# Gate unit 0 ahead of the last two spatial mixes, its sample column in a branch bank

## The diff under test

Gate unit 0 is issued between the mix of block 5 and the mixes of blocks 6 and 7. Its sample column goes to column 48 of bank 4, not of bank 6. ScalarE gets one more small sigmoid, which copies that column out of bank 4 ahead of the first branch product ("g0"), and the late sigmoid over the sample columns starts at column 49. The wait on the last block's GELU moves to unit 1.

```diff
-        def proj(bufs, n, pa, scol, side=None):
+        def proj(bufs, n, pa, scol, side=None, sbank=6):
...
-                    ins = pe.matmul(ps[6][:, scol:scol + 1], lhsT=w3[:, c, :], rhs=hsT[:, c:c + 1], start=(c == 0), stop=(c == 15))
+                    ins = pe.matmul(ps[sbank][:, scol:scol + 1], lhsT=w3[:, c, :], rhs=hsT[:, c:c + 1], start=(c == 0), stop=(c == 15))
...
+        pe.wait_ge(gm_act.sem, gm_act.at((OWN - 2, "gv")))
+        proj(wbuf4, NG, 0, 48, sbank=4)
         vb_mix(OWN - 2)
         vb_mix(OWN - 1)
         for m in range(32):
             n, cb, br = NG + m, m // 2, m % 2
             if m >= 2:
                 pe.wait_ge(proj_act.sem, proj_act.at(n - 2))
-            elif m == 0:
+            elif m == 1:
                 pe.wait_ge(gm_act.sem, gm_act.at((OWN - 1, "gv")))
                 pe.wait_ge(gm_dve.sem, gm_dve.at((OWN - 1, "ob", 0)))
-            proj(wbuf4, n, 2 * br, (48 if br == 0 else 64) + cb)
+            if m >= 1:
+                proj(wbuf4, n, 2 * br, (48 if br == 0 else 64) + cb)
...
             if m == 0:
+                pe.wait_ge(gm_act.sem, gm_act.at("g0"))
                 pe.wait_ge(gm_dve.sem, gm_dve.at("oaz"))
                 pe.wait_ge(gm_dve.sem, gm_dve.at((OWN - 1, "ob", 1)))
...
             gelu_v(2 * (i % 3), 128, 16, i, i - 1 if i >= 1 else "s")
+        act.wait_ge(proj_pe.sem, proj_pe.at(NG))
+        act.activation(out=sm[:, 48:49], in_=ps[4][:, 48:49], func=AF.Sigmoid).then_inc(gm_act.sem, gm_act.up("g0"))
...
-        act.activation(out=sm[:, 48:80], in_=ps[6][:, 48:80], func=AF.Sigmoid).then_inc(proj_act.sem, proj_act.up("sm_g"))
+        act.activation(out=sm[:, 49:80], in_=ps[6][:, 49:80], func=AF.Sigmoid).then_inc(proj_act.sem, proj_act.up("sm_g"))
```

## The computation

```python
h = rmsnorm(x, norm_g) @ w_in            # split into ..., u, vb, z_b, g_a, g_b
u = jax.nn.gelu(u)
vn = layernorm(jax.nn.gelu(vb), ln_g, ln_b)            # 1024 channels, 8 groups
vc = vn.reshape(B, T // 128, 128, 8, 128)              # blocks of 128 positions
mixed = einsum('gts,bcsgd->bctgd', tril(w_s), vc) + b_s
o_b = u * mixed
y_a = (o_a * silu(z_a)) @ w_proj_a
y_b = (o_b * silu(z_b)) @ w_proj_b
mix = sigmoid(g_a) * y_a + sigmoid(g_b) * y_b          # g_a, g_b: 2048 columns each
y = rmsnorm(x + mix @ w_out, norm_f_g)
```

## The kernel as it stood

| what | value |
|---|---|
| time, median of 3 | 1671.88 us (1671.25 to 1798.8) |
| span of the profiled execution, slowest core (7) | 1671.0 us |
| spans of the 8 cores | 1658.9 to 1671.0 us |
| PE busy | 1535.6 us (92%) |
| DVE busy | 866.4 us (52%) |
| ACT busy | 765.3 us (46%) |
| mean granted TensorE clock, core 7 | 0.974 |
| PE share of the chain that ended last | 77% |

### Profiler output for the unedited kernel

The page is one execution under the profiler, slowest core; times in us unless marked ns, Lnnn a source line. Parts: engine busy times, 40 slices in busy tenths (PEclk is TensorE's granted clock), DMA queues, the critical chain, the costliest instruction groups (busy, mean ns, idle before and its releaser), DMA issues.

```text
span 1671.0 us, 29708 instructions; the slowest of 8 cores (1658.9 to 1671.0 us)
## 1 busy us (share of the span) xinstructions
PE 1535.6 (92%) x10786; PEld 755.1 (45%) x10786; DVE 866.4 (52%) x1472; ACT 765.3 (46%) x1160; POOL 157.2 (9%) x313
## 2 busy tenths in 40 slices
PE   4999998999988798898989889899899999999997
PEld 2666644444433343434435245454444444444443
DVE  3877710015778678586877979606611111111334
ACT  3766622100166787888989994373211101111112
POOL 1223221000010000000000000101011111100000
PEclk9999999999988999999999999999999999999999
DMA  8888536543213121112020112943156664343343
GB/s 204 277 252 257 162 68 98 89 72 53 40 33 64 20 39 20 39 20 39 10 46 5 20 20 42 167 128 88 23 104 127 124 117 83 66 74 57 152 160 118
DMA packets 41534, 149.30 MB, mean 89 GB/s; under 512 B 5657, under 2 KB 6188, under 8 KB 35119
## 3 DMA queue, kind: packets, MB, share of 16 engines
q0 software_dynamic: 28032, 89.68, 28.7%
q1 hardware_dynamic: 13362, 57.72, 10.6%
HBM read 192.97 MB, written 25.18 MB: 131 GB/s over the span
## 4 chain that ended last, share of the span: by engine, by line
PE 77%; DVE 7%; ACT 7%; issue 4%; DMA 3%; POOL 0%; DVEq 0%; ACTq 0%; POOLq 0%
PE psall L841 23%; PE psall L916 7%; PE psall L881 7%; PE psall L1121 7%; PE psall L705 7%; PE psall L1134 6%; DVE arena L1711 4%; PE psall L1061 3%; ACT arena L1249 3%; PE psall L987 3%; PE psall L1004 3%; PE psall L988 3%; PE psall L897 3%; ACT arena L1266 2%; DMA arena<-pool_ki,arena 2%
## 5 line engine op out<-in xcount | busy, mean ns | idle before, releaser
L841 PE MATMUL psall<-arena 128*128 128x512 bf16 x1824 | 444.8, 380 | 1.7 <-DVE arena L1485 1.2
L1711 DVE TENSOR_SCALAR_CACHE_REDUCE arena<-arena 128x512 uint8<-128x512 f32 (+7 forms) x128 | 334.3, 2611 | 14.2
L1249 ACT ACTIVATE arena<-psall 128x1024 bf16<-128x1024 f32 x288 | 284.1, 1026 | 57.6 <-PE psall L881 56.3
L916 PE MATMUL psall<-arena 128*128 128x512 bf16 x768 | 208.0, 384 | 1.9 <-ACT arena L1274 1.9
L881 PE MATMUL psall<-arena 128*128 128x512 bf16 x576 | 178.8, 396 | 29.9 <-ACT arena L1249 27.6
L1858 DVE TENSOR_TENSOR arena<-psall,arena 128x512 f32<-128x512 f32 x64 | 41.2, 686 | 280.8 <-PE psall L1122 280.8
L1266 ACT ACTIVATE arena<-psall 128x512 bf16<-128x512 f32 x288 | 169.5, 597 | 25.6 <-PE psall L988 9.3
L1354 ACT ACTIVATE arena<-psall 128x512 f32<-128x512 f32 x32 | 19.2, 599 | 304.9 <-PE psall L848 304.9
L841 PEld LDWEIGHTS psall<-arena 128*128 128x128 bf16 x1824 | 115.4, 97 | 94.5 <-issue 3.6
L705 PE MATMUL psall<-arena 128*128 128x512 bf16 x512 | 144.8, 383 | 10.7 <-ACT arena L1188 7.3
L848 PE MATMUL psall<-arena 128*128 128x1 bf16 x891 | 147.7, 166 | 0.0
(11 more groups left out here) (301 smaller groups left out, 1736.6 us busy)
## 6 DMA issues: line engine op xcount, KB each, us to landing
arena<-x_all SPq DMA_DIRECT2D x40, 1024.0 KB, 7.4
arena<-wfm POOLq DMA_DIRECT2D x80, 512.0 KB, 6.1
arena<-wout POOLq DMA_DIRECT2D x16, 512.0 KB, 6.7
y_own<-arena POOLq DMA_DIRECT2D x8, 1024.0 KB, 4.4
spill<-arena SPq DMA_DIRECT2D x24, 256.0 KB, 4.9
arena<-spill SPq DMA_DIRECT2D x3, 2048.0 KB, 17.6
knew<-arena POOLq DMA_DIRECT2D x32, 128.0 KB, 4.5
vnew<-arena POOLq DMA_DIRECT2D x32, 128.0 KB, 5.9
```

The source lines that it names most:

```text
L841: pe.matmul(ps[pa + hf][:, 0:512], lhsT=w3[:, c, :], rhs=hT3[:, c, hf * 512:(hf + 1) * 512], start=(c == 0), stop=(c == 15))
L916: pe.matmul(ps[banks[hf]][:, 0:512], lhsT=w3[:, c, :], rhs=hT3[:, c, hf * 512:(hf + 1) * 512], start=(c == 0), stop=(c == 15))
L1249: act.activation(out=Rb[n % 4], in_=psall[:, pa * 512:(pa + 2) * 512], func=AF.Relu).then_inc(idx_act.sem, idx_act.up(n))
L1711: v = done(dve.tensor_scalar(out=jnk3[:, 0:span], in0=accs[i % 2][:, 0:span], scalar1=TC[:, k:k + 1], scalar2=None, op0=ALU.is_ge, op1=ALU ...
```

## A guess before measuring

The prediction took a chain of TensorE and VectorE as the bound: the last two mixes wait for norms and additions. Branch product 0 5.3 us earlier, less a 0.2 us wait, nets 5.1: 1671.9 - 5.1 = 1666.8 us, range 1664.0 to 1670.3.

## Timing with the edit

New time over old: 0.9973, so close to no change.

With the change the kernel took 1669.43 us (median of 12 runs, from 1664.55) against 1673.07 us for the kernel before, run beside it (median of 12, from 1670.76). The ratio is 0.9973, with a 95% interval of 0.9963 to 0.9982, so it is 0.27% faster. Each median includes two runs in which the cores of one die ran markedly slower; the ratio leaves those out.

A forecast was written before the change was run, and what follows sets the result against it.

The forecast's parts named there:

- The clock's share: Gate unit 0: granted clock 0.53 in 1190 to 1195 slowed its first chunks; after, full pace, 0.457 us a chunk.
- its 5.3 us: Branch product 0, behind unit 0 and mixes 6 and 7: starts at 1198.0 instead of 1203.27, 5.3 us earlier.
- The danger that the prediction named: Short gaps around the mixes still halve the clock (2 to 4 us), late VectorE holds branch product 1: 1673 us.
- The column's sigmoid: ScalarE ahead of branch product 0: new one-column sigmoid, with the 1.28 us table load, ends near 1196.4, off the path.
- The part given back: Branch product 1: TensorE arrives at 1209.0, the first gate multiply ends at 1209.1; a wait of 0.2 us.
- The step that came out short: Whole kernel: the net 5.1 us comes off the time in full, 1671.9 - 5.1 = 1666.8 us.
- its base: Whole kernel before the change: a time of 1671.9 us, from which the gain was subtracted.

## Afterwards

### Why the prediction was right, and where its sizes were off

**The main cause.** The kernel is faster because gate unit 0, 7.3 us of TensorE's work that depends on neither mix, now fills the time in which TensorE waited for the norm and the additions of VectorE. The wait of 4.15 us ahead of the last mix is gone, and branch product 0 starts 11.01 us after the mix of block 5 instead of 16.46 us. With unit 0 put between the two mixes, so that it fills this one gap alone, branch product 0 started 11.52 us after the mix of block 5, which is nearly the whole gain. With the clock kept up but the work in the old order, it started at 15.20 us: most of the gain is the order, the rest the clock.

**The clock's share.** The prediction counted, inside its 5.3 us, that the clock would no longer fall. That was right and can be parted from the rest: with unused matmuls in the gap and the old order, branch product 0 started at 15.20 us on every core. The low clock was therefore 1.26 us of the 5.45 on the core that the prediction read, and the order 4.19 us. The granted clock of that stretch, five microseconds from 4.9 us behind the mix of block 5, rose from 0.50 to 1.00 while the DMA share stayed at 0.70 and 0.69. The danger that the prediction named, that the short gaps around the mixes would still halve the clock, did not come: in both traces of the changed kernel all cores show 1.00 from 1172 to 1222 us.
The Trainium skill's page "TensorE: Matmul & The Clock Gate", section "What's actually happening", says that the throttled clock is the default state and that activity releases it. The stretch agrees: 0.50 where TensorE had been idle for 4.15 us, 1.00 where unused matmuls had kept it busy.

**What the prediction did not see** is that the cost of the low clock is not one number. Before the change the stage took 16.3 to 16.5 us on five cores and 17.8 us on three, so the gain of a core is 5.0 to 6.6 us. On the five the clock fell during the gap; on the three it fell only at its end and was low under more of gate unit 0, which took 9.7 us instead of 8.4. The prediction read only the slowest core, one of the five.

**The column's sigmoid.** The prediction said that the table load and the sigmoid end ahead of the last additions, off the path. They did, by 1.56 us before branch product 0 started. With the old order and only the column moved, they stood on the path and moved branch product 0 from 16.46 to 18.52 us. So the move of the column is a price, not a gain, and the new order hides it.

**The part given back.** The prediction had branch product 1 wait 0.2 us, since VectorE's two products of 4.91 us start later and the first gate multiply follows them. That is what happened, with the multiply directly behind the products: it measured 11.22 instead of 10.96 us from branch product 0 to 1, so 0.26 us.

**The step that came out short** is the last one, the carrying over of the stage's net 5.1 us to the time. In the stage the sum was good, and in its parts: 5.45 - 0.26 = 5.2 us on the core that it was read from (5.3 - 0.2 = 5.1 us forecast). The medians moved by only 3.6 us (1673.07 to 1669.43). By the ratio (0.9973) it is 4.5 us (3.0 to 6.2), and when both kernels were timed again it was 4.7 us by the medians (1670.74 to 1666.08) and 6.5 us by the ratio (2.5 to 10.7). Both intervals hold the 5.1 us, so the times do not show this step to be wrong; they are too coarse to confirm it closely. The prediction also took 1671.9 us as its base, and the kernel before came out at 1673.07 and 1670.74 us in two sets. So 1669.4 us stands where 1666.8 us was forecast: 1.2 us of the 2.6 are the base and 1.5 us the smaller step of the medians. That the first set still falls inside the range of 1664.0 to 1670.3 us, by 0.9 us, is partly luck; the stage is the evidence.

Nothing behind the stage gives time back: from branch product 1 to the end it is 456.8 us in the traces of both kernels. What varies is the arrival: in the five other traces the slowest core reached the mix of block 5 between 1184.0 and 1187.4 us, and in the first trace of the changed kernel at 1190.1 us. As the time is that of the latest of 8 cores, this spread enters it in full. The late arrival did not repeat in the second trace of the same kernel. The longer spans tend to go with the lower clock: in the first trace of the change, the core with the longest span (1669.1 us) had the lowest mean granted clock, 0.972, and that with the shortest (1653.9 us) had 0.979; in the trace of the kernel before these are 1671.0 us at 0.974 and 1658.9 us at 0.978. Why the clock differs between cores that run the same program was not tried and stays open.

### What to carry to other kernels

When the last few items of a software pipeline wait on another engine, look for a block of work further on that depends on none of them and issue it into the largest of these gaps; here the gain was about the gap (4.19 us for one of 4.15) plus what the low clock behind it had cost (1.1 to 2.6 us). Check first what the moved block writes: here one column in a bank still in use had to move, and its early copy costs 2.06 us where nothing hides it. For a gain of a few microseconds, compare starts and distances within the stage on all cores: in the changed kernel they repeat to 0.01 us, while the cores reach the beginning of the stage 6 to 15 us apart.

### What the runs showed of the hardware

- The same idle gap of TensorE cost two different amounts. Compared with the kernel whose gap was filled (15.20 us), the stage was 1.1 to 1.3 us longer on five cores and 2.6 us longer on three. What differs is when the clock fell. Windows of the kernel before (span; PE, PEld, DVE, ACT, POOL busy; granted clock; DMA share; GB/s), the gap of 4.15 us and then gate unit 0, first on core 7, one of the five, then on core 0, one of the three:

```profile
1189.12:1193.27 4.15, 0.00 (x0) 0.03 (x1) 3.17 (x5) 0.93 (x2) 1.60 (x3) 0.64 0.24 19
1194.91:1203.27 8.36, 8.36 (x49) 3.75 (x50) 8.15 (x14) 0.00 (x0) 0.00 (x0) 0.87 0.09 17
```

```profile
1177.58:1181.73 4.15, 0.00 (x1) 0.03 (x1) 3.16 (x5) 0.93 (x2) 1.60 (x3) 0.98 0.17 14
1183.37:1193.10 9.73, 9.73 (x48) 4.09 (x49) 9.52 (x17) 0.00 (x0) 0.00 (x0) 0.74 0.15 25
```

- On core 7 the clock fell within the gap (0.64 on its mean), on core 0 only at its end (0.98). Under the mix of block 7 it was 0.50 on both. Unit 0 then had a mean of 0.87 on core 7 and 0.74 on core 0, where it took 1.37 us longer. What sets the moment at which the clock falls was not tried. The Trainium skill's page "TensorE: Matmul & The Clock Gate", section "What's actually happening", says of a kernel's start that the number of matmuls run at the low clock differs from run to run of one kernel. Here cores that run the same program differ in the same way behind a gap.
- Three short gaps of 0.72, 0.21 and 0.95 us within 4 us did not lower the clock (1.00 on all cores in both traces of the changed kernel). Nor did the 1.44 us ahead of branch product 0 with unit 0 between the mixes.
- Where a branch product waited on ScalarE's small sigmoid (with only the column moved, and with unit 0 between the mixes), TensorE started 0.36 us after its end; behind VectorE's addition it started 0.14 us after (1201.00 to 1201.14). With only the column moved, the table load of 1.28 us started 0.08 us after the end of the matmul that it waited for, and the sigmoid 0.01 us after the load ended. The Trainium skill's page "ScalarE: Activation LUTs", section "What ACT_TABLE_LOAD costs", gives 1283 ns for the load, which agrees, and about 1380 ns more for a drain; neither ahead of the load nor behind it does this trace, with ScalarE idle before, show such a time, and the measured chain is what counts.
